# First projections: queries and gate of two tiles as seven half products, and another order of a tile

## The chip, the cores and the metric

One core of a Trainium2 chip runs the whole program. The metric is the device time of one execution in microseconds, the median of several runs. All data are 32-bit floats.

## The reference

Two layers follow each other. The change lies in the first one, in its input projection. Cut to that:

```python
h = _rmsnorm(x, g_pre) * (1.0 + scale[:, None]) + shift[:, None]
proj = h @ w_in                                  # 2048 x 1024 @ 1024 x 3072
aq, ak, av, ag, rkv, rg, gq, gkk, gv, gg = jnp.split(proj, ...)   # aq, ag: 512 wide
attn = _sliding_window_attention(aq, ak, av, sinks) * jax.nn.silu(ag)
rkv = rkv + (_shift(rkv) - rkv) * mu_rkv
xw = h + (h_prev - h) * mu_w                     # tanh(xw @ w1) @ w2: decay "w"
xa = h + (h_prev - h) * mu_a                     # (xa @ a1) @ a2:     rate "a"
gk = log_sigmoid((h @ gk1) @ gk2 + gk_b) / 16    # its running sum is stored
```

Two of the ten parts are of interest: the queries `aq` and the attention's gate `ag`. Each is 512 channels of h times a 1024 x 512 block of `w_in`.

## The kernel before, in words

The program has several stages one after the other, with a barrier of all engines between them. The first is `first_projections` (L132). It walks over 2048 tokens in 16 tiles of 128 (`tile_pairs`, L79): a loop of seven turns whose body holds two tiles (`tile.b` 0 and 1), and a last pair written out. For each tile it makes all projections of h, and stores them as one row of 3712 columns per token in DRAM (`stage1`). A barrier closes it, and the mixers (from L642 on) read `stage1`.

Each engine has its own program, and semaphores tie them. TensorE (L299 to L406) does in each tile, in this order:

- `channels` (L321, matmul at L325) makes a block of 128 channels by 128 tokens from 8 matmuls of 128 columns each. Three such blocks are k, gq, gk (bank 3); then the lora products of w and a (L345, from the shifted sums xm); then six blocks rk and v (banks 4 and 5).
- `tokens` (L328, matmul at L331) makes av, rg and gk1 (bank 6, `av_rg_proj`), then gv and gg, 512 columns wide (bank 0, `gv_gg_proj`).
- The w and a products (L368), the transpose of gk1_tok (L372), four blocks of q (bank 2), the gate matmul (L381, waits `gk1T_ready`), six transposes of mixT (L386), eight transposes of the next x (`turn_x`, L307, waits `xn_ready`), and four blocks of ag (bank 7).

A matmul of 32-bit floats stands in the trace as two instructions, so four blocks of eight matmuls are 64 of them.

ScalarE copies banks to `st`, the tile's staging buffer (two of them, `st[:, 0]` and `st[:, 1]`). In its order: lora (L459), bank 3, gk1_tok, av, the sigmoid of rg (L467), gv and the sigmoid of gg (L469, L470), the sigmoid of w and a (L472, waits `wa_taken`), then `norm_x` of the next tile (L413 Square, GpSimd's three small steps at L277 to L279, L415 the scaled copy, which makes `xn_ready`), then q, rkv, the next h, the gate's Exp and Ln, and last the sigmoid of ag (L487). An ACT_TABLE_LOAD comes where the function changes.

VectorE copies rkv and mixes it (L570 to L576), multiplies rg by its sigmoid (L581, waits `rg_sigmoid`), gg by its own (L583, waits `gg_sigmoid`), adds the constants to w and a (L586, L587, `wa_taken`), copies gk1T (L589, `gk1T_ready`), treats the gate (L592 to L595), takes the next h (L500), makes the shifted sums xm for the next tile (`shift_tokens`, L509 to L513, into xn and xm_a), scans the gate (L605) and multiplies ag (L624). Both engines take their instructions strictly in the order written.

GpSimd does only the small steps of `norm_x` in this stage, and in the last tile some products for the mixers (L290 to L297). SyncE loads the weights at the start (first the modulation's weights `ada_w`, then `w_in` in the order k, rkv, gk1, rg, gv, q, x of tile 2, ag), stores each tile with one DMA, and loads x one tile ahead.

Of the kernel before, what the change touches and what calls it, by code (L numbers as in the profile page):

```python
# [131 lines left out]
def first_projections(nc, A, arena, w_rest, tables, stage1, keep, const, ahead):  # L132
# [5 lines left out]
    with ExitStack() as ctx:  # L138
# [35 lines left out]
        place = lambda c: moved[c] if c in moved else c + GK1 if c >= C_GQ else c  # L174
        w_in = lambda k, a, e: w_head[:, k, a:e] if k < W_HEAD else w_rest[:, k - W_HEAD, a:e]
        with nc.Block() as block:
            @block.sync
            def _(sp):
# [46 lines left out]
                for c in range(2):  # L225
                    fetch_ada(c)
                for tile in tile_pairs(sp):
                    i, n = tile.t, tile.n
# [16 lines left out]
                    if tile.more:  # L245
                        sp.dma_start(stage1[bass.ds(i * P, P), :], st[:, tile.b, :]).then_inc(S[f"stage_stored{tile.b}"], 16)
                    else:
                        sp.dma_start(stage1[bass.ds(i * P, P), M_SG:M_SG + 512], st[:, tile.b, M_SG:M_SG + 512]).then_inc(S[f"stage_stored{tile.b}"], 16)
                    if isinstance(i, int) and i == TILES - 2:
                        sp.wait_ge(S["chunk_used"], 2)  # L250
# [2871 lines left out]
```

## Time and profile before

| | |
|---|---|
| median of 3 runs | 3576.78 us (3574.77 to 3579.02) |
| the profiled execution's own time | 3580.01 us |
| its span in the profile | 3578.2 us |
| mean granted clock of TensorE | 0.99 |
| busy over the span | PE 97%, DVE 55%, ACT 45%, POOL 20% |
| DMA | 407.93 MB, 31% of 16 engines in the main queue |

Busy shares are of the whole program. `first_projections` is its first 813 us. A view of the profile by windows tells the busy time of each engine in a stretch and the granted clock (1.00 is 2.4 GHz, 0.50 is 1.2 GHz). The timeline tells each instruction's start and length, with the idle time before it in square brackets and what ended it. Matmuls are pipelined: in a dense row the next starts before the modelled end of the one before, so the time of a piece of work is read from start to start.

### The profile page before, as it was taken

To read this page: it belongs to the slowest core of one execution; us is meant where nothing else is said; L and a number is where in the kernel's file an instruction comes from. 1 tells how busy PE (TensorE), PEld (TensorE's weight loads), DVE (VectorE), ACT (ScalarE), POOL (GpSimd) and SP (SyncE) were. 2 spreads that over 40 slices of the span, in tenths; PEclk is the share of its full clock that TensorE was granted. 3 is DMA by queue.
4 is the path that set the end of the run, shared out by engine and by line. 5 is a ranking of instruction groups with operands and counts; after the bars stand their busy time and mean duration, and the time that the engine had idled before them with its cause. 6 is when DMAs were issued, how large, how long until landed. Compare 5 with 4: busy or idle time off the path is not lost. (4 is left out here: it accounts for less than half of the span.)

```text
span 3578.2 us, 70731 instructions
## 1 busy us (share of the span) xinstructions
PE 3463.6 (97%) x28420; PEld 2680.8 (75%) x28420; DVE 1956.2 (55%) x4847; ACT 1624.9 (45%) x3703; POOL 704.5 (20%) x948
## 2 busy tenths in 40 slices
PE   6999999997999999989999999999999999999999
PEld 5888988885666666668787788777887677666676
DVE  5233323335777777624688778666676434444442
ACT  2222333224444444411777666877773433333340
POOL 0000000004444444310000000221110232223320
PEclk9999999997999999999999999999999999999999
DMA  9111111115122222151111114333334455555553
GB/s 312 61 48 54 54 54 54 52 66 153 71 77 77 79 88 90 59 166 59 52 55 53 53 53 163 122 110 126 107 106 176 171 200 182 215 217 218 206 184 121
DMA packets 181977, 407.93 MB, mean 114 GB/s; under 512 B 38320, under 2 KB 120256, under 8 KB 161600
## 3 DMA queue, kind: packets, MB, share of 16 engines
q1 hardware_dynamic: 173264, 394.65, 31.0%
q0 software_dynamic: 2016, 7.34, 0.5%
q8 instruction: 191, 3.13, 0.3%
q10 hardware_dynamic: 6416, 2.08, 0.2%
q14 instruction: 90, 0.74, 0.1%
HBM read 292.87 MB, written 111.15 MB: 113 GB/s over the span
## 5 line engine op out<-in xcount | busy, mean ns | idle before, releaser
L2901 ACT ACTIVATE at_pT<-at_bank 128x512 f32<-128x512 f32 (+3 forms) x320 | 154.3, 531 | 516.3 <-PE at_bank L2750 516.1
L2048 PEld LDWEIGHTS p_bank<-p_hT,w_in_rest 128*128 128x128 f32 x3072 | 345.5, 192 | 14.9 <-issue 12.4
L2048 PE MATMUL p_bank<-p_hT,w_in_rest 128*128 128x128 f32 x3072 | 350.2, 276 | 2.1 <-DVE p_st L2332 1.3
L325 PE MATMUL p_bank<-p_hT,w_in_rest 128*128 128x128 f32 x2720 | 349.2, 275 | 0.0
L325 PEld LDWEIGHTS p_bank<-p_hT,w_in_rest 128*128 128x128 f32 x2720 | 326.4, 192 | 0.0
L2169 ACT ACTIVATE p_r<-p_acc,p_mid 128x384 f32<-128x384 f32 (+13 forms) x224 | 292.9, 1308 | 60.5 <-DVE p_acc L2359 56.2
L2039 PE MATMUL p_bank<-arena,p_hT 128*128 128x512 f32 (+2 forms) x768 | 242.0, 467 | 1.3 <-ACT p_hT L2163 1.3
L2229 ACT ACTIVATE p_r<-p_bank,ahead_rows 128x512 f32<-128x512 f32 (+3 forms) x304 | 167.9, 634 | 156.0 <-PE p_bank L2142 144.0
L325 PE MATMUL p_bank<-p_hT,arena 128*128 128x128 f32 x1632 | 228.9, 276 | 4.2 <-ACT p_hT L421 2.9
L2347 DVE SCALAR_TENSOR_TENSOR p_acc<-p_r,ahead_rows,p_acc 128x512 f32<-128x512 f32 (+3 forms) x266 | 173.0, 704 | 102.4 <-ACT p_r L2229 100.0
L2130 PE MATMUL p_bank<-p_hTg,arena 128*128 128x256 f32 x1024 | 226.7, 381 | 1.7 <-ACT arena L2191 1.7
L2130 PE MATMUL p_bank<-p_hTg,w_in_rest 128*128 128x256 f32 x1024 | 228.2, 381 | 0.0
L2130 PEld LDWEIGHTS p_bank<-p_hTg,w_in_rest 128*128 128x128 f32 x1024 | 192.7, 190 | 42.0 <-issue 15.9
L2130 PEld LDWEIGHTS p_bank<-p_hTg,arena 128*128 128x128 f32 x1024 | 193.2, 190 | 39.5 <-issue 13.2
L2922 DVE CUSTOM_DVE_ANT_0 at_s<-at_bank,at_bias 128x512 f32<-128x512 f32 (+3 forms) x304 | 170.6, 613 | 94.1 <-PE at_bank L2737 91.7
L325 PEld LDWEIGHTS p_bank<-p_hT,arena 128*128 128x128 f32 x1632 | 204.7, 192 | 7.8 <-issue 4.5
L2039 PEld LDWEIGHTS p_bank<-arena,p_hT 128*128 128x128 f32 x768 | 142.4, 191 | 89.4 <-issue 69.2
L2365 DVE TENSOR_SCALAR_CACHE_REDUCE p_tie<-p_acc,p_mid 128x384 f32<-128x384 f32 (+13 forms) x126 | 186.3, 1479 | 13.8 <-ACT p_mid L2171 9.8
L2750 PEld LDWEIGHTS at_bank<-ident,at_s 128*128 128x128 f32 x1088 | 122.2, 142 | 44.6 <-issue 36.5
L2895 ACT ACTIVATE at_s<-at_s,at_nm 128x640 f32<-128x640 f32 (+15 forms) x128 | 152.5, 1199 | 3.5 <-DVE at_nm L2927 3.3
L2750 PE MATMUL at_bank<-ident,at_s 128*128 128x128 f32 x1088 | 150.3, 278 | 3.7 <-ACT at_pT L2901 3.7
L277 POOL TENSOR_TENSOR arena<-arena 128x1 f32<-128x1 f32 x16 | 3.0, 189 | 723.1 <-ACT p_xn L413 723.1
(483 smaller groups left out, 6584.9 us busy)
## 6 DMA issues: line engine op xcount, KB each, us to landing
arena<-combined SPq DMA_DIRECT2D x98, 1024.0 KB, 4.7
stage<-p_st SPq DMA_DIRECT2D x15, 1856.0 KB, 5.9
arena<-stage SPq DMA_DIRECT2D x15, 1856.0 KB, 7.5
at_rest<-stage SPq DMA_DIRECT2D x16, 1280.0 KB, 8.4
stage<-x_or_pr SPq DMA_DIRECT2D x128, 128.0 KB, 1.8
combined<-p_hT SPq DMA_DIRECT2D x16, 896.0 KB, 4.2
p_ada<-in_ada_w SPq DMA_DIRECT2D x8, 1024.0 KB, 9.2
p_xt<-in_x SPq DMA_DIRECT2D x16, 512.0 KB, 3.3
```

The source lines that it names most:

```text
L325: last = mm(out, w_in(k, at, at + P), hT[:, k, 1:P + 1], start=(k == 0), stop=(k == KD - 1))
L2039: last = mm(bank[:, 0:width], hTs[:, n % 2, k, :], weights(k, c, c + width), start=(k == 0), stop=(k == KD - 1))
L2048: last = mm(bank[:, m * P:(m + 1) * P], weights(k, c + m * P, c + (m + 1) * P), hTs[:, n % 2, k, :], start=(k == 0), stop=(k == KD - 1))
L2130: last = mm(gate_bank[:, 0:2 * P], weights(k, c, c + P), hTg[:, g % 2, k, :], start=(k == 0), stop=(k == KD - 1))
L2169: ch.link(f(flat(r[:, :, :])[:, 0:L], acc[:, slot.buf_a, 0:L], ACT.Sign, scale=-1.0, bias=m, accum_out=tally[:, 0:1]))
L2229: f(r[:, q, 0:width_], FRONT[q][:, 0:width_], ACT.Relu, scale=wi[:, slot.a, head:head + 1]).then_inc(S["relu_done"], 1)
L2347: last = stt(part, r[:, q, 0:width_], sgn, part, ALU.mult, ALU.add)
L2365: ch.link(ts(tie[:, 0:L], acc[:, slot.buf_b, 0:L], m[:, 0:1], 0.0, ALU.is_ge, ALU.add, accum_out=cnt[:, 0:1]))
L2750: last = tr(TURNED[j % 2][:, e * P:(e + 1) * P], s[:, step % 2, g, at + e * P:at + (e + 1) * P], ident[:, :])
L2895: f(s[:, step % 2, g, 0:w], s[:, step % 2, g, 0:w], ACT.Exp, scale=-1.0, bias=nm[:, n % 2, h:h + 1], accum_out=den[:, n % 2, h:h + 1]).the ...
L2901: f(flat(pT[:, g, at // P:(at + wide) // P, :]), TURNED[j % 2][:, 0:wide], ACT.Copy).then_inc(S["pT_taken"], 1)
L2922: v.tensor_tensor_reduce(out=s[:, step % 2, g, at:at + w], in0=FRONT[front_of(j) + g][:, 0:w], in1=bias_of(n)[:, at:at + w], scale=HEAD ** ...
```

## The change

Queries and gate of two tiles are computed together in the second tile of each pair. With the two tiles' h as a 2 x 2 block matrix (tokens of either tile, either half of the 1024 inputs) and the weights as another (q and ag, either half), seven products of half the depth and four blocks each stand for eight (Strassen's scheme in Winograd's form). A product is 16 matmuls in banks 2 and 7 by turns. Sums of weights (S1, S2, S4, and one over the ag weights) are made once by GpSimd, sums of h (T1 to T4, in the buffers xn and xm_a) once per pair, also by GpSimd. VectorE combines the products in `take`, 8 additions or copies of 512 columns per pair, and the sigmoid of ag and its product follow for both tiles at the pair's end, on ScalarE and VectorE. The copy of q on ScalarE falls away.

The order of a tile changes with it. The lora matmuls stand behind rkv. In the first tile of a pair (b = 0) gv and gg are made last, behind `turn_x`; in the second (b = 1) they stay where they were, and the products stand at the places 1, 2 | gate | 6, 7 | transposes | 3 | turn_x | 4, 5. In b = 1 `norm_x` of the next tile waits for product 7, which reads xn. A tile's store is two DMAs, and q and ag of a pair are stored by two more. The modulation's gate is loaded and summed in four quarters instead of two halves: one at the start, and all of them summed in the last pair instead of at the end of tile 15.

The diff, cut to its core (SyncE, then GpSimd, TensorE, ScalarE and VectorE; a line of "..." marks what is left out, and 16 leading blanks are cut):

```diff
+def fetch_gate_part(e):
+    sp.dma_start(gate_part, ada_src[:, :, 2 * D + e * 256:2 * D + (e + 1) * 256]).then_inc(S["part_loaded"], 16)
...
-for c in range(2):
-    fetch_ada(c)
+fetch_gate_part(0)
...
+    for c, e in others:
+        sp.dma_start(stage1[bass.ds(i * P, P), c:e], st[:, tile.b, c:e]).then_inc(S[f"stage_stored{tile.b}"], 16)
+    if tile.b == 1:
+        sp.wait_ge(S["pair_staged"], tile.turn + 1)
+        sp.dma_start(pair_columns(stage1[bass.ds(i * P - P, P), 0:2 * M_SG]), pair_columns(st[:, 0, 0:2 * M_SG])).then_inc(S["pair_stored"], 16)
+        sp.dma_start(pair_columns(stage1[bass.ds(i * P, P), 0:2 * M_SG]), pair_columns(st[:, 1, 0:2 * M_SG])).then_inc(S["pair_stored"], 16)
...
+def weight_sums():
+    pool.wait_ge(S["first_added"], 2)
+    pool.wait_ge(S["q_weights"], 16 * A_KV * KD)
+    pool.wait_ge(S["ag_weights"], 16 * A_KV * KD)
+    at = place(C_AG)
+    for k in range(4):
+        q0, q1, ag0, ag1 = w_in(k, 0, 512), w_in(4 + k, 0, 512), w_in(k, at, at + 512), w_in(4 + k, at, at + 512)
+        ch.link(pool_tt(S1[:, k, :], ag0, ag1, ALU.add))
+        ch.link(pool_tt(S2[:, k, :], S1[:, k, :], q0, ALU.subtract))
+        pool_tt(S4[:, k, :], q1, S2[:, k, :], ALU.subtract)
+        last = pool_tt(ag0, q0, ag0, ALU.subtract)
+    last.then_inc(S["weights_summed"], 1)
...
+def h_sums(turn):
+    n = 2 * turn + 2
+    pool.wait_ge(S["hT_act"], n)
+    pool.wait_ge(S["hT_dve"], n)
+    pool.wait_ge(S["k_lora_proj"], n)
+    b11, b21, b12, b22 = (hTs[:, e, 4 * k:4 * k + 4, 1:P + 1] for e in range(2) for k in range(2))
+    ch.link(pool_tt(T1, b12, b11, ALU.subtract))
+    pool_tt(T3, b22, b12, ALU.subtract)
+    ch.link(pool_tt(T2, b22, T1, ALU.subtract))
+    pool_tt(T4, T2, b21, ALU.subtract).then_inc(S["h_summed"], 1)
...
+x_norm(2)
+weight_sums()
...
+    if tile.b == 0:
+        h_sums(tile.turn)
+    if not isinstance(tile.t, int):
+        x_norm(tile.n + 2)
...
+        if spot >= 2:
+            pe.wait_ge(S["prod_taken"], 7 * tile.turn + spot - 1)
+        bank = B[(2, 7)[spot % 2]]
+        for c in range(4):
+            for k in range(4):
+                last = mm(bank[:, c * P:(c + 1) * P], left(k)[:, c * P:(c + 1) * P], right[:, k, :], start=(k == 0), stop=(k == 3))
...
         last = channels(B[3][:, at * P:(at + 1) * P], c)
-    pe.wait_ge(S["xm_ready"], n)
-    pe.wait_ge(S["lora_loaded"], 64)
-    for k in range(KD):
-        for e in range(2):
-            half = slice(64 * e, 64 * e + 64)
-            last = mm(B[3][half, 3 * P:4 * P], lora_w[:, k, half], xms[e][:, k, :], start=(k == 0), stop=(k == KD - 1))
-    last.then_inc(S["k_lora_proj"], 1)
     pe.wait_ge(S["tok_taken"], i)
     pe.wait_ge(S["rkv_weights"], 64)
...
     last.then_inc(S["v_proj"], 1)
+    pe.wait_ge(S["xm_ready"], n)
+    pe.wait_ge(S["lora_loaded"], 64)
+    for k in range(KD):
...
     tokens(B[6][:, 0:P], C_AV, P)
     tokens(B[6][:, P:P + 256 + GK1], C_RG, 256 + GK1).then_inc(S["av_rg_proj"], 1)
-    pe.wait_ge(S["gv_weights"], 32)
-    tokens(B[0][:, :], C_GV, 512).then_inc(S["gv_gg_proj"], 1)
+    if tile.b == 1:
+        gv_gg(B[0])
     pe.wait_ge(S["lora_ready"], n)
-    pe.wait_ge(S["dve_staged"], i)
+    if tile.b == 0:
+        pe.wait_ge(S["prod_taken"], 7 * tile.turn)
     for e in range(2):
         half = slice(64 * e, 64 * e + 64)
         last = mm(B[7 if e else 1][:, 0:R_W], loraT[half, :], wa2[half, :], start=True, stop=True)
     pe.wait_ge(S["gk1_taken"], n)
     pe.wait_ge(S["raw_taken"], n)
     tr(B[5][0:GK1, 2 * P:3 * P], gk1_tok[:, :], ident[:, :]).then_inc(S["gk1_turned"], 1)
-    pe.wait_ge(S["q_taken"], i)
-    pe.wait_ge(S["q_weights"], 16 * A_KV * KD)
...
-        last = channels(B[2][:, c * P:(c + 1) * P], c * P)
...
+    if tile.b == 1:
+        pe.wait_ge(S["gg_taken"], i)
+        pe.wait_ge(S["q_weights"], 16 * A_KV * KD)
+        product(1)
+        pe.wait_ge(S["wa_taken"], n)
+        product(2)
     pe.wait_ge(S["gk1T_ready"], n)
...
     mm(B[3][:, 0:P], gk2[:, :], gk1T[:, :], start=True, stop=True).then_inc(S["gate_proj"], 1)
...
+    if tile.b == 1:
+        pe.wait_ge(S["weights_summed"], 1)
+        pe.wait_ge(S["h_summed"], tile.turn + 1)
+        product(6)
+        product(7)
     pe.wait_ge(S["mix_ready"], n)
...
     last.then_inc(S["rkv_turned"], 1)
+    if tile.b == 1:
+        product(3)
+        pe.wait_ge(S["gg_taken"], n)
+    pe.wait_ge(S["wa_taken"], n)
     if tile.more:
-        pe.wait_ge(S["gg_taken"], n)
-        pe.wait_ge(S["wa_taken"], n)
         turn_x(n + 1)
...
-    for c in range(4):
-        last = channels(B[7][:, c * P:(c + 1) * P], C_AG, c * P)
...
+    if tile.b == 1:
+        product(4)
+        product(5)
+    else:
+        gv_gg(B[2])
...
+    if tile.b == 1:
+        take_gv_gg(B[0]).then_inc(S["gg_sigmoid"], 1)
     act.wait_ge(S["wa_taken"], n)
     f(out(M_WA, M_GQ), out(M_WA, M_GQ), ACT.Sigmoid)
     if tile.more:
+        if tile.b == 1:
+            act.wait_ge(S["prod_done"], 7 * tile.turn + 4)
         norm_x(n + 1, n)
-    act.wait_ge(S["q_proj"], n)
-    f(out(M_Q, M_K), B[2][:, :], ACT.Copy).then_inc(S["q_taken"], 1)
...
+    if tile.b == 0:
+        take_gv_gg(B[2]).then_inc(S["gg_sigmoid"], 1)
...
+        for e in range(2):
+            act.wait_ge(S["prod_taken"], 7 * tile.turn + 6 + e)
+            f(gated[e], st[:, e, M_SG:M_SG + 512].rearrange("p (k t) -> p k t", t=P), ACT.Sigmoid).then_inc(S["ag_sigmoid"], 1)
...
+    if q == 1:
+        last = v.tensor_copy(q1, bank)
+    elif q == 2:
+        last = tt(q0, bank, q1, ALU.add)
+    elif q == 7:
+        last = tt(ag1, bank, q1, ALU.add)
+    elif q == 4:
+        last = tt(ag0, ag1, bank, ALU.subtract)
+    else:
+        if q == 5:
+            tt(ag1, bank, ag1, ALU.add)
+        last = tt(q1, bank, q1, ALU.add)
+    last.then_inc(S["prod_taken"], 1)
...
+    ch.link(tt(gz[:, 0, :], gz[:, 0, :], gz[:, 1, :], ALU.subtract))
+    ch.link(ts(gz[:, 0, :], gz[:, 0, :], 1.0 / 16.0, None, ALU.mult))
+    v.tensor_tensor_scan(out(M_GB, M_GV), ones[:, :], gz[:, 0, :], 0.0, ALU.mult, ALU.add).then_inc(S["scanned"], 1)
+    dve.wait_ge(S["gg_taken"], n)
+    dve.wait_ge(S["scanned"], n)
+    dve.sem_inc(S["dve_staged"], 1)
+    if tile.b == 1:
+        take(tile.turn, 4)
+        take(tile.turn, 5)
+        if tile.more:
+            shift_tokens(n + 1, hTs[:, 0])
+        for e in range(2):
+            dve.wait_ge(S["ag_sigmoid"], 2 * tile.turn + 1 + e)
+            ag = st[:, e, M_SG:M_SG + 512].rearrange("p (k t) -> p k t", t=P)
+            if e == 0:
+                ch.link(tt(ag, ag, gated[e], ALU.mult))
+            else:
+                tt(ag, ag, gated[e], ALU.mult).then_inc(S["pair_staged"], 1)
     if not tile.more:
```

## Rows read from the trace of the kernel before

**Rows 1.** Windows: length, busy (x) of PE, PEld, DVE, ACT, POOL, PEclk, DMA, GB/s

```profile
100.00:795.00 695.00, 695.00 (x5401) 611.57 (x5400) 220.98 (x646) 204.14 (x396) 13.03 (x42) 1.00 0.12 50
```

**Rows 2.** Timeline of TensorE in the fourth tile. Columns: start us, us, engine line op

```profile
207.91 2.74 PE L331 MATMUL p_bank<-arena,p_hT 128*128 128x512 f32 x6
...
214.87 0.70 PE L368 MATMUL p_bank<-p_wa,p_loraT 64*128 64x256 f32 x4
...
215.62 0.83 PE L325 MATMUL p_bank<-p_hT,arena 128*128 128x128 f32 x6
...
222.86 0.48 PE L381 MATMUL p_bank<-p_gk1T,p_gk 16*128 16x128 f32 x2
223.28 0.87 PE L386 MATMUL p_bank<-ident,arena 128*128 128x128 f32 x6
223.99 1.04 PE L307 MATMUL p_bank<-ident,p_xn 128*128 128x128 f32 x8
224.86 0.83 PE L325 MATMUL p_bank<-p_hT,arena 128*128 128x128 f32 x6
...
232.00 0.83 PE L325 MATMUL p_bank<-p_hT,arena 128*128 128x128 f32 x6
```

**Rows 3.** Timeline, third tile: TensorE's rg matmuls end, ScalarE goes on

```profile
160.19 2.74 PE L331 MATMUL p_bank<-arena,p_hT 128*128 128x512 f32 x6
...
160.75 1.28 ACT L467 ACT_TABLE_LOAD   x1
162.04 0.38 ACT L467 ACTIVATE p_st<-p_bank 128x256 f32<-128x256 f32 x1
```

**Rows 4.** Timeline of VectorE, fourth tile: sum of w, copy of gk1T two instructions later

```profile
216.01 0.41 DVE L586 TENSOR_TENSOR p_st<-p_bank,p_wa 128x256 f32<-128x256 f32 x1
...
216.68 0.27 DVE L589 COPY p_gk1T<-p_bank 16x128 f32<-16x128 f32 x1
```

**Rows 5.** Timeline of ScalarE, fourth tile: sigmoid of w and a, norm of the next x

```profile
216.79 0.63 ACT L472 ACTIVATE p_st<-p_st 128x512 f32<-128x512 f32 x1 [1.15 <-DVE p_st L587]
217.33 1.04 ACT L413 ACTIVATE p_xn<-p_xt 128x1024 f32<-128x1024 f32 x1
...
219.66 1.15 ACT L415 ACTIVATE p_xn<-p_xt,arena 128x1024 f32<-128x1024 f32 x1 [1.20 <-POOL arena L279]
```

**Rows 6.** Groups by line, 0 to 900 us: the table load ahead of the rg sigmoid

```profile
L467 ACT ACT_TABLE_LOAD x7 | 9.0, 1283 | 0.0
```

**Rows 7.** Timeline of TensorE, first tile: start, lora, rkv; waits in square brackets

```profile
38.11 1.01 PE L325 MATMUL p_bank<-p_hT,arena 128*128 128x128 f32 x6 [2.93 <-ACT p_hT L421]
...
45.29 0.32 PE L345 MATMUL p_bank<-p_xn,p_lora_w 128*64 128x128 f32 x1
...
48.51 0.91 PE L325 MATMUL p_bank<-p_hT,arena 128*128 128x128 f32 x6 [1.25 <-DMA w_in_rest<-in_w_in]
```

**Rows 8.** Windows around an idle TensorE, columns as in rows 1

```profile
38.90:42.20 3.30, 3.30 (x18) 3.30 (x17) 3.27 (x12) 1.28 (x1) 0.00 (x0) 0.50 1.06 388
2714.90:2717.90 3.00, 0.00 (x0) 0.00 (x0) 0.00 (x0) 0.76 (x2) 0.00 (x0) 1.00 0.31 108
2718.40:2728.40 10.00, 9.07 (x30) 5.66 (x28) 3.78 (x18) 5.12 (x12) 0.00 (x0) 0.50 0.99 331
```

**Rows 9.** Timeline of SyncE's queue and of GpSimd: last gate weights, a large product

```profile
70.85 5.46 SPq L222 DMA_DIRECT2D w_in_rest<-in_w_in  x10
...
828.08 2.35 POOL L845 TENSOR_TENSOR b_cT<-b_G,b_r_masks 128x1024 f32<-128x1024 f32 x1 [3.09 <-DMA b_alibi<-in_k_alibi]
```

**Rows 10.** Timeline, end of the stage: VectorE, GpSimd, TensorE

```profile
805.00 0.42 DVE L617 TENSOR_TENSOR arena<-arena,ahead_rows 128x256 f32<-128x256 f32 x1
...
806.68 1.02 POOL L293 TENSOR_TENSOR arena<-arena 128x4 f32<-128x4 f32 x1 [3.47 <-DVE arena L620]
...
809.85 0.22 POOL L297 TENSOR_SCALAR ahead_chunk_of<-ahead_chunk_of 128x2 f32<-128x2 f32 x1
...
812.92 1.19 PE L945 MATMUL b_banks<-arena,ahead_sums 128*128 128x256 f32 x2 [5.55 <-PEq L51]
```

More of the change, by code:

```diff
@@ L244, in _ @@
                     sp.wait_ge(S["dve_staged"], n)
[L245 to L250, printed above, removed]
-                        sp.dma_start(gate_row, row(A["ada_b"][0:1, 2 * D:3 * D])).then_inc(S["rows_loaded"], 16)
-                        sp.dma_start(np_row, row(A["norm_post"][0:1, :])).then_inc(S["rows_loaded"], 16)
+                    for c, e in others:
[4 more added lines that the diff above has]
+                        sp.dma_start(pair_columns(stage1[bass.ds(i * P, P), 0:2 * M_SG]), pair_columns(st[:, 1, 0:2 * M_SG])).then_inc(S["pair_stored"], 16)
                 sp.wait_ge(S["ahead_scaled"], 1)
@@ L567, in _, with gate_gg @@
                     out = lambda a, b: st[:, tile.b, a:b]
+                    def gate_gg(bank):
+                        dve.wait_ge(S["gg_sigmoid"], n)
+                        tt(out(M_SG + 768, M_SG + 1024), bank[:, 256:512], out(M_SG + 768, M_SG + 1024), ALU.mult).then_inc(S["gg_taken"], 1)
+                    if isinstance(tile.t, int):
+                        chunk(0 if tile.b == 0 else 3)
+                    if tile.b == 0:
+                        dve.wait_ge(S["pair_staged"], tile.turn)
                     ch.link(v.tensor_copy(rkvT[:, :, 0:1], rkvT[:, :, P:P + 1]))
@@ L589, in _ @@
                     v.tensor_copy(gk1T[:, :], B[5][0:GK1, 2 * P:3 * P]).then_inc(S["gk1T_ready"], 1)
+                    if tile.b == 1:
+                        take(tile.turn, 1)
+                        take(tile.turn, 2)
                     dve.wait_ge(S["gate_proj"], n)
@@ L595, in _ @@
                     ch.link(ts(gz[:, 0, :], gz[:, 0, :], 0.0, None, ALU.min))
+                    if isinstance(tile.t, int) and tile.b == 0:
+                        chunk(1)
+                    if tile.b == 1:
+                        take(tile.turn, 6)
+                        take(tile.turn, 7)
+                        take(tile.turn, 3)
                     if tile.more:
@@ L622, in _ @@
                         tt(heads(kk), heads(kk), spread(lengths[:, 4:8].unsqueeze(2), [P, 4, HEAD]), ALU.mult).then_inc(S["kk_made"], 1)
-                    dve.wait_ge(S["act_staged"], n)
-                    tt(out(M_SG, M_SG + 512), B[7][:, :], out(M_SG, M_SG + 512), ALU.mult).then_inc(S["dve_staged"], 1)
-                    if isinstance(tile.t, int) and tile.t == TILES - 2:
-                        for c in range(2):
-                            chunk(c)
+                    if isinstance(tile.t, int) and tile.b == 0:
+                        chunk(2)
                     ch.start_over()
```

123 lines of the change are left out of this document (78 added, 45 removed).

## The prediction

> **What bounds the kernel now.** I read the slices of the page first: the stage that changes is the first 813 us. The windows from 100 to 795 us then show TensorE busy for 695.00 of 695 us at granted clock 1.00, VectorE for 221 and ScalarE for 204, and the DMA engines at a share of 0.12 [rows 1]. So the stage is TensorE's alone, and in the steady part none of its waits costs anything. A matmul taken away is worth its full time, and a wait that opens costs its full length. The timeline of one tile tells both: what a piece of TensorE's work takes, and how much of it lies between a result and its reader. The reader is to see there that two large pieces, gv/gg (207.91 to 214.87, 6.96 us) and q (215.62 to 222.86), lie between the av/rg matmuls and the gate matmul [rows 2]. Nothing waits today because they fill that stretch.
>
> **What is removed.** Four blocks of eight matmuls take from 224.86 to 232.00 us, 7.14 us or 0.223 us per matmul [rows 2]. Per pair, q and ag were 4 x 32 = 128 matmuls and become 7 x 16 = 112 of the same shape. 16 x 0.223 = 3.57 us, times 8 pairs: **-28.6 us**. The stage spends 16 x 7.14 x 2 = 228 us on them, so this is its eighth.
>
> **What opens in the first tile of a pair.** There gv/gg goes behind turn_x, and q is gone. From E, where the last av/rg matmul is issued, TensorE has only w and a with the small transpose (214.87 to 215.62, 0.75 us), the gate matmul (0.42), six transposes (0.71), and then turn_x [rows 2]. The two results it needs come over other engines, each in its written order:
> - gk1T_ready. ScalarE ends the rg sigmoid at E+2.2: in the third tile E is 160.19, a table load runs from 160.75 to 162.04, the sigmoid takes 0.38 [rows 3]. VectorE multiplies rg (0.1 us later), then w, a and the copy at a pitch of 0.34 us (216.01 to 216.68 for two of them), the copy taking 0.27 [rows 4]: 2.3 + 3 x 0.34 + 0.27 = E+3.6. With a tenth for the semaphore TensorE goes on at E+3.7, but is through at E+0.75. Wait: 2.95 us.
> - xn_ready. wa_taken comes with the end of a's sum, E+2.3 + 2 x 0.34 + 0.41 = E+3.4. The sigmoid of w and a, GpSimd's steps and the scaled copy take 219.66 + 1.15 - 216.79 = 4.0 us [rows 5], so turn_x starts at E+7.6. TensorE gets there at 3.7 + 0.42 + 0.71 = E+4.8. Wait: 2.8 us.
>
> Together 5.7 us, more than the pair saves. The load ahead of that sigmoid is counted 7 times [rows 6]: it is the loop's first tile, and the last pair, written out, has none, so 1.28 us less. 7 x 5.7 + 4.4 = **+44.3 us**. If the compiler no longer put that load there, all eight would wait 4.4: 9 us less, my lower bound. A rule of the Trainium skill (ScalarE: Activation LUTs, What ACT_TABLE_LOAD costs) adds a drain of some 1.4 us to each switch of table. The row shows 1.29 us from the load's start to the sigmoid's. By the page the sum would be 7 x 1.4 = 10 us more; the row decides.
>
> **The clock.** After an idle 2.93 us at the stage's start TensorE resumed at 38.11 [rows 7], and the granted clock was 0.50 (1.2 GHz) from 38.9 to 42.2 although the engine was busy throughout [rows 8]. Half of those 3.3 us is lost: 1.7. After 3.00 idle us at 2714.9 it was 0.50 for 10 us of nearly busy engine [rows 8], up to 5 us lost. The idle 1.25 us before 48.51 [rows 7] left it at 1.00. The new stretch is 2.95 idle, 1.1 light, 2.8 idle, so nearer to the first two. I take 1.7 a tile, as the work behind it is the same dense kind: 8 x 1.7 = **+13.6 us**; ends 0 and +40.
>
> **The second tile of a pair.** gv/gg and product 1 (3.57) cover wa_taken; product 2 covers gk1T. h_sums starts when the lora matmuls are through, and gv/gg (6.96) and two products alone are 14 us before product 6. GpSimd's price I bound by its 128x1024 product of 2.35 us [rows 9]: at 512 columns between 1.2 and 2.35, so four sums take 5 to 10 us, hidden. norm_x waits for product 7 and then needs 2.33 + 1.15 + some 0.3 us = 3.8 [rows 5], against 0.71 + 3.57 = 4.3 for the transposes and product 3: hidden with half a microsecond to spare. `take` (8 passes of about 0.7 us) stands one product behind a product of 3.57 us on VectorE, which is busy a third of the time. shift_tokens and the two late ag products lie in front of the next tile's rkv, and the lora matmuls behind rkv, so xm_ready is early. Product switches wait at most a tenth of a microsecond each as other semaphores do (222.76 computed, 222.86 seen in rows 2), perhaps half of the six per pair: 8 x 0.3 = **+2.4 us** (0 to 4.8).
>
> **Once.** In the first tile the lora matmuls filled part of the wait for the rkv weights; they run from 45.29 to 47.26, then TensorE stood 1.25 us and went on at 48.51 [rows 7]. Behind rkv they come on top: **+1.9 us**. The weight sums: the last ag weights are issued by 76.3 us [rows 9]; 16 sums of 1.2 to 2.35 us take 19 to 38 us. Product 6 of the second tile comes near 120 us, with h_sums still to go. At 1.3 us a sum, the value I take, they end at 105 to 110 us: nothing. At the upper bound 10 us are late.
>
> **The end.** DMA of q and ag, and GpSimd's ahead steps, now follow the last pair's `take`. Before, the last matmul ended 5.55 us ahead of the next stage's first at 812.92. VectorE's step at 805.00, GpSimd's at 806.68 and its last at 809.85 + 0.22 are a chain of 5.1 us that lay beside the ag matmuls [rows 10]. Now it starts after two adds, a sigmoid and a product, 3 us behind the last matmul: 8.1 - 5.5 = **+2.6 us** (0 to 4). The DMA queue: two more stores a pair on SyncE, which stands in pair_staged until about 9 us into the next tile; its next duty is the x load late in that tile. Nothing. The quarters of the gate (1 MB each at a DMA share of 0.12) are fetched and summed by VectorE beside the last pair: nothing, unless VectorE's cover goes; they replace sums of the same size.
>
> **Sum.** -28.6 + 44.3 + 13.6 + 2.4 + 1.9 + 2.6 = **+36 us**. On the profiled execution's own 3580.0 us that is 3616; it lies 3.2 us above the median of 3576.8, which I predict: 3576.8 + 36 = **3613 us**.
>
> **Rivals.**
> - The same waits, but the clock stays at 1.00, because 1.1 us of work cuts the idle time in two: 3599. For it, no row shows a fall after less than 2.9 idle us; against it, the light piece is small.
> - The clock stays low for longer, as at 2718: 5 us a tile, 3613 + 26 = 3639.
> - GpSimd ends the weight sums late: 3623. For it, the product of rows 9; against it, the time to 120 us.
> - Other side: the chain over ScalarE and VectorE in the first tile is hidden, so that the saved matmuls count: 3577 - 28.6 + 6.9 = 3555. Its point is the wait per first tile, clock included: all else sums to -21.7 us, so below 2.7 us the kernel gains. It would need both norm_x to start ahead of wa_taken and the gate matmul to come later. For it, no such wait shows today and the saving is certain; against it, ScalarE reaches norm_x only behind the sigmoid of w and a in its written order.
> - The waits shrink to about 3 us, no difference: 3577.
>
> **How the numbers follow.** Forecast 0.5, clock stays 0.2, clock longer 0.1, sums late 0.05, other side 0.1, no difference 0.05. A measurement of this kernel tells some 0.2%, 7 us, from no change. Faster 0.1, same 0.05, slower 0.85. The range leaves out the last two and half of the long clock: 3585 (table load gone and most of the clock's term, 3613 - 9 - 13.6 - 5) to 3636.
>
> **What would show it.** In the profile after, in every first tile of a pair: TensorE idle before the gate matmul (released by VectorE's copy of gk1T) by 2.95 us and before turn_x (released by ScalarE's scaled copy) by 2.8, without load 1.7 and 2.8; 0.50 in the clock at the start of gv/gg; each pair some 4 us longer than before (5.7 + 1.7 + 0.3 - 3.6). In the second tiles, dense matmuls, and no wait for h_summed. The mixers start some 36 us later than 812.9. If the waits before the gate matmul and turn_x are missing or under 2.7 us in all, the forecast is wrong; if they are there and the clock is 1.00, its term is.

## The result and the profile after

The change made the kernel **slower**, by 1.1%: 3616.11 us, the median of four runs (3614.65 to 3619.31), against 3576.48 for the kernel before beside them. The ratio is 1.0109, with a 95% interval of 1.0097 to 1.0122: +39.6 us where +36 was forecast, 3616 where 3613 was. The profiled execution took 3619.31 us (before 3580.01).

The page first: the busy row, and the granted clock in 40 slices of 90 us.

```profile
PE 3460.1 (96%) x28164; PEld 2670.4 (74%) x28164; DVE 2046.5 (57%) x4927; ACT 1615.8 (45%) x3687; POOL 764.0 (21%) x996
...
PEclk9999999997999999999999999999999999999999
```

TensorE has 256 instructions fewer, the 128 matmuls that the change saves. Its clock row reads digit for digit as in the page of before: a fall of a few microseconds vanishes in a slice of 90, and so do the waits. The windows show both. Columns as in rows 1: length, busy of TensorE, weight load, VectorE, ScalarE, GpSimd, then the granted clock, DMA share, GB/s.

```profile
100.00:830.00 730.00, 698.12 (x5277) 607.15 (x5276) 295.33 (x734) 199.19 (x390) 56.57 (x78) 0.97 0.15 56
170.90:177.60 6.70, 1.71 (x11) 1.00 (x9) 2.05 (x7) 4.26 (x7) 0.94 (x3) 0.79 0.00 0
175.00:181.40 6.40, 4.02 (x13) 2.72 (x12) 1.66 (x7) 3.88 (x10) 0.94 (x3) 0.50 0.25 82
```

In the stage's steady part TensorE is busy for 698.12 of 730 us at clock 0.97, where it had been 695.00 of 695 at 1.00 [rows 1]. The two short windows show where: 1.71 us of work in 6.7 us, and behind it a stretch at clock 0.50 although gv/gg runs there densely. The timeline of TensorE in a first tile (b = 0) gives the two waits:

```profile
170.21 0.70 PE L435 MATMUL p_bank<-p_wa,p_loraT 64*128 64x256 f32 x4
170.84 0.28 PE L439 MATMUL p_bank<-ident,p_gk_tok 128*16 128x128 f32 x1
173.78 0.48 PE L449 MATMUL p_bank<-p_gk1T,p_gk 16*128 16x128 f32 x2 [2.66 <-DVE p_gk1T L711]
...
177.65 1.97 PE L351 MATMUL p_bank<-ident,p_xn 128*128 128x128 f32 x8 [2.38 <-ACT p_xn L489]
179.41 3.82 PE L375 MATMUL p_bank<-arena,p_hT 128*128 128x512 f32 x6
```

The gate matmul starts 3.57 us behind the first w/a product, and turn_x 7.44. Both waits name the releaser of the forecast: VectorE's copy of gk1T and ScalarE's scaled copy. From turn_x on the same 8 transposes take 1.76 us instead of 0.87 [rows 2]: half the clock.

In a second tile (b = 1) nothing waits. From 119.34 to 139.34 the row is dense:

```profile
119.34 0.83 PE L393 MATMUL p_bank<-p_hT,arena 128*128 128x128 f32 x6
...
122.69 3.96 PE L393 MATMUL p_bank<-p_hT,w_in_rest 128*128 128x128 f32 x34
126.58 0.48 PE L449 MATMUL p_bank<-p_gk1T,p_gk 16*128 16x128 f32 x2
126.99 3.84 PE L393 MATMUL p_bank<-p_xn,p_ada 128*128 128x128 f32 x32
...
134.90 3.74 PE L393 MATMUL p_bank<-p_hT,p_ada 128*128 128x128 f32 x32
138.47 1.04 PE L351 MATMUL p_bank<-ident,p_xn 128*128 128x128 f32 x8
```

Two products take 7.24 us (119.34 to 126.58), so one is 3.57 with a seam of 0.05 to 0.1, and product 3 takes 3.57 (134.90 to 138.47). Product 6 at 126.99 waits neither for the sums of weights nor for h_sums.

How long a pair is, VectorE's copy of rk tells, once per tile (line 570 before, 692 after). Its timeline, with the mixing behind it:

```profile
200.13 0.69 DVE L692 COPY p_rkvT<-p_bank 128x512 f32<-128x512 f32 x1 [8.73 <-PE p_bank L369]
...
205.08 4.70 DVE L698 SCALAR_TENSOR_TENSOR arena<-arena,p_rkvT 128x128 f32<-128x128 f32 x6
...
258.54 0.69 DVE L692 COPY p_rkvT<-p_bank 128x512 f32<-128x512 f32 x1 [4.22 <-PE p_bank L369]
...
263.57 1.67 DVE L698 SCALAR_TENSOR_TENSOR arena<-arena,p_rkvT 128x128 f32<-128x128 f32 x6
...
299.29 0.69 DVE L692 COPY p_rkvT<-p_bank 128x512 f32<-128x512 f32 x1 [8.73 <-PE p_bank L369]
```

A pair is 299.29 - 200.13 = 99.16 us. The eight starts in the first tiles of pairs give 99.7, 99.3 and 99.2, then 99.0 to 99.1. The kernel before had these copies at 199.16 and 294.60: 95.44 us. So a pair is 3.6 us longer; the forecast said some 4.

The stage's start and its end, the places where the forecast was off:

```profile
49.12 1.62 PE L369 MATMUL p_bank<-p_hT,arena 128*128 128x128 f32 x6 [3.94 <-DMA w_in_rest<-in_w_in]
...
62.94 0.32 PE L419 MATMUL p_bank<-p_xn,p_lora_w 128*64 128x128 f32 x1
...
64.84 0.94 PE L375 MATMUL p_bank<-arena,p_hT 128*128 128x128 f32 x6
```

```profile
846.62 1.02 POOL L337 TENSOR_TENSOR arena<-arena 128x4 f32<-128x4 f32 x1 [22.93 <-DVE arena L767]
```

```profile
851.47 1.19 PE L1089 MATMUL b_banks<-arena,ahead_sums 128*128 128x256 f32 x2 [9.23 <-PEq L51]
```

TensorE waits 3.94 us for the rkv weights, and then the six blocks take 13.7 us (49.12 to about 62.8) instead of 10.8 [rows 7], because the clock was at 0.50 behind that wait, to about 55.5 us. At the end, TensorE is idle 9.23 us before the next stage, where it was 5.55 [rows 10].

**The ledger.** The next stage starts at 851.47 instead of 812.92: +38.55 us.

| part | forecast | measured | how |
|---|---|---|---|
| first tile's start | +1.9 | +5.5 | av/rg matmuls at 64.84, before 59.30 |
| seven looped pairs | +28.9 | +26.3 | periods summed |
| last pair | +2.8 | +3.1 | av/rg matmuls of its first tile to the last matmul: 759.18 to 842.24, before 727.38 to 807.37 |
| end | +2.6 | +3.7 | 9.23 - 5.55 |
| all | +36 | +38.6 | 851.47 - 812.92 |

(The forecast's pair is 5.7 + 1.7 + 0.3 - 3.57 = 4.13 us, its last one 2.8.) The rest of the program is another 0.8 us longer, within what runs differ by.

### The profile page after: what moved, and what is told of

Its sections match the earlier page's. It is cut to its first block and busy times, and to the rows that moved or that the text cites. A ratio compares the mean times of both kernels' runs of the same rounds, so it can differ in the third digit from the quotient of the medians.

```text
span 3617.5 us, 70606 instructions
## 1 busy us (share of the span) xinstructions
PE 3460.1 (96%) x28164; PEld 2670.4 (74%) x28164; DVE 2046.5 (57%) x4927; ACT 1615.8 (45%) x3687; POOL 764.0 (21%) x996
## 5 line engine op out<-in xcount | busy, mean ns | idle before, releaser
L2192 PEld LDWEIGHTS p_bank<-p_hT,w_in_rest 128*128 128x128 f32 x3072 | 345.4, 192 | 14.0 <-issue 12.4
L2192 PE MATMUL p_bank<-p_hT,w_in_rest 128*128 128x128 f32 x3072 | 350.0, 276 | 1.3 <-DVE p_st L2476 1.3
L369 PE MATMUL p_bank<-p_hT,w_in_rest 128*128 128x128 f32 x1440 | 187.1, 278 | 0.0
L369 PEld LDWEIGHTS p_bank<-p_hT,w_in_rest 128*128 128x128 f32 x1440 | 175.1, 195 | 0.0
L2881 PE MATMUL at_bank<-KT,at_qT 64*128 64x512 f32 (+3 forms) x608 | 137.5, 562 | 0.0
L2906 PE MATMUL at_bank<-at_pT,VC 128*64 128x128 f32 x2176 | 133.5, 276 | 0.1
L2906 PEld LDWEIGHTS at_bank<-at_pT,VC 128*64 128x64 f32 x2176 | 118.1, 137 | 18.5 <-issue 14.3
```

The costliest lines, as they stand in the source:

```text
L369: last = mm(out, w_in(k, at, at + P), hT[:, k, 1:P + 1], start=(k == 0), stop=(k == KD - 1))
L2192: last = mm(bank[:, m * P:(m + 1) * P], weights(k, c + m * P, c + (m + 1) * P), hTs[:, n % 2, k, :], start=(k == 0), stop=(k == KD - 1))
L2881: last = mm(FRONT[front_of(j) + g][:, 0:w], qT_of(n)[rows, c, :], KT[rows, at:at + w], start=True, stop=True)
L2906: last = mm(OUT[64 * g:64 * g + 64, c * P:(c + 1) * P], VC[:, kt, 64 * g:64 * g + 64], pT[:, g, kt, :], start=(kt == 0), stop=(kt == ORDER ...
```

## The experiments

Theory: in every first tile of a pair two results come late to TensorE (gk1T after the load of ScalarE's table, xn after the sigmoid of w and a), and behind the idle time the clock falls. Rivals: the clock has another cause; one wait alone carries the cost; it is GpSimd's new work that costs; the products themselves cost more than their matmuls. The nine kernels are the changed kernel with the edit shown, some with the edit of an earlier one too, as the text says. Ratios are to the kernel before, run beside them (medians 3578.6 for warm, no_load, norm_early and fill, 3577.4 for fill_calm, lora_first, extra and best, 3577.8 for warm_no_load).

### warm: fill both waits with matmuls that nobody reads

Two blocks of 8 matmuls go into bank 0, which is free there; the outputs don't change.

```diff
 tr(B[5][0:GK1, 2 * P:3 * P], gk1_tok[:, :], ident[:, :]).then_inc(S["gk1_turned"], 1)
+if tile.b == 0:
+    channels(B[0][:, 0:P], C_AK)
...
+if tile.b == 0:
+    channels(B[0][:, 0:P], C_AK)
 pe.wait_ge(S["wa_taken"], n)
```

> The changed kernel with 16 needless matmuls in every first tile of a pair, 8 behind the transpose of gk1_tok and 8 ahead of turn_x, into bank 0, which nobody reads before turn_x overwrites it (the outputs stay the reference's). Each batch is 1.8 us long and lies inside a wait of 2.7 and 2.4 us. Theory (waits plus a fall of the granted clock behind them, some 1.5 us a pair): the waits shrink but gk1T and xn arrive when they did, so the time changes only by the clock's part: granted clock 1.00 in every pair, 3616 - 12 = 3604. Rival (the clock's fall costs nothing that the waits don't hide, or it falls anyway): 3616. Rival (the matmuls are in the way): 3616 to 3630.

Measured: 3600.63 us, ratio 1.006 [1.0044, 1.0077]; the theory's 3604 is 3 us off. TensorE's timeline and its window:

```profile
167.50 0.70 PE L435 MATMUL p_bank<-p_wa,p_loraT 64*128 64x256 f32 x4
...
171.07 0.48 PE L451 MATMUL p_bank<-p_gk1T,p_gk 16*128 16x128 f32 x2 [0.88 <-DVE p_gk1T L715]
...
174.95 1.09 PE L351 MATMUL p_bank<-ident,p_xn 128*128 128x128 f32 x8 [0.80 <-ACT p_xn L493]
```

```profile
100.00:780.00 680.00, 668.65 (x5208) 588.49 (x5208) 278.30 (x703) 194.39 (x376) 49.73 (x71) 1.00 0.15 56
```

The gate matmul still starts 3.57 us behind the first w/a product and turn_x 7.45, so the chain over the other engines is what it was. Only the idle time is gone, all but 0.88 and 0.80 us, and with it the low clock: 1.00 over the loop. Pairs are 97.45 us (156.49 to 253.94 for the copy of rk). So **1.6 us of a pair are the clock's** (99.06 - 97.44; forecast 1.7). Over 8 pairs this is 13 us of the 15.5 between the medians. In the profiles another 1.4 us lie in the very first tile, which the edit doesn't touch ahead of its av/rg matmuls (at 63.41 us, not 64.84): the wait for the rkv weights was 3.01 us here and the stretch at half clock behind it 3.4 us long, not 3.94 and 6.8.

### no_load: no table load in front of the sigmoid of rg

A sigmoid of one column ahead of the tanh of the lora part brings the table earlier, into time when TensorE doesn't wait.

```diff
+if tile.b == 0:
+    ch.link(f(loraT[0:64, 0:1], B[3][0:64, 3 * P:3 * P + 1], ACT.Sigmoid))
 f(loraT[0:64, :], B[3][0:64, 3 * P:4 * P], ACT.Tanh)
```

> The changed kernel with one sigmoid of one column ahead of the tanh in every first tile, so that the table that both need is loaded there and no load stands between av/rg and the rg sigmoid. Theory: gk1T and xn come 1.28 us earlier in each of the seven tiles of the loop, 3616 - 9 = 3607, first wait 1.4 us instead of 2.7. By the page on the activation tables, with a drain of some 1.4 us at each switch, it would be 3616 - 19 = 3597. Rival (the rg sigmoid is not on the chain, a DMA or TensorE's own queue is): 3616.

Measured: 3614.03 us, ratio 1.0099 [1.0082, 1.0116]. A miss: 2 us gained (4 if each kernel is set beside the before of its own session) where the theory gave 9.

```profile
167.70 0.70 PE L435 MATMUL p_bank<-p_wa,p_loraT 64*128 64x256 f32 x4
...
169.87 0.48 PE L449 MATMUL p_bank<-p_gk1T,p_gk 16*128 16x128 f32 x2 [1.26 <-DVE p_gk1T L713]
...
173.74 1.97 PE L351 MATMUL p_bank<-ident,p_xn 128*128 128x128 f32 x8 [2.58 <-ACT p_xn L489]
```

```profile
173.00:180.00 7.00, 6.26 (x14) 3.64 (x15) 4.02 (x12) 5.65 (x10) 0.00 (x0) 0.52 0.25 75
```

The wait itself shrank as the theory says, from 2.66 to 1.26 us: the gate matmul starts 2.17 us behind the first w/a product, not 3.57. But the pair is 98.94 us (156.69 to 255.63), 0.1 shorter than in the changed kernel, not 1.4. The stretch at 0.50 comes once per pair and lasts 6.8 us as before, but it lies elsewhere. In the changed kernel it runs from 174.8 to 181.5 us, and its first 2.9 us are wait; here it runs from 172.8 to 179.7, only 0.9 of it ahead of turn_x, and the rest lies on the transposes and gv/gg. So what the edit gave, the clock took. That needed a test of its own:

### warm_no_load: the same edit where the clock stays up

Both edits together, the first block of dummies cut to 4 matmuls, since the first wait is shorter.

> The kernel of the run warm (needless matmuls in both waits of a first tile, so that the clock stays at 1.00) with the table load moved as in the run no_load; the first batch is 4 matmuls, 0.9 us, to fit the shorter wait. In the run no_load the first wait shrank by 1.4 us in each pair, yet the pair took 98.98 us instead of 99.06 and the time fell by 3 us instead of 9. Theory (the load's 1.28 us was worth its full length, and the clock's later fall took it back): with the clock at 1.00 the pair goes from 97.44 to 96.2 us, and the time is 3601 - 9 = 3592. Rival (another result is late anyway and the load was never worth more than 0.1 us a pair): pairs of 97.4, 3600. By the page on the activation tables, a drain of 1.4 us would go with it: pairs of 94.8, 3582.

Measured: 3591.49 us, ratio 1.0037 [1.0023, 1.0051]. VectorE's copy of rk comes at 154.24 and 250.28, a pair of 96.04 us, 1.4 less than with warm alone. In TensorE's timeline:

```profile
165.26 0.70 PE L435 MATMUL p_bank<-p_wa,p_loraT 64*128 64x256 f32 x4
...
167.42 0.48 PE L452 MATMUL p_bank<-p_gk1T,p_gk 16*128 16x128 f32 x2 [0.36 <-DVE p_gk1T L718]
...
171.29 1.09 PE L351 MATMUL p_bank<-ident,p_xn 128*128 128x128 f32 x8 [0.80 <-ACT p_xn L494]
```

So the table load is worth 1.4 us per looped pair when the clock stays at 1.00, and 0.1 when it doesn't: with 7 loads 9.8 us expected from the pairs, 9.1 measured against warm. The load's row is 1.28 us and the sigmoid starts 1.30 behind its start; the chain shortened by 1.40. The Trainium skill (ScalarE: Activation LUTs, What ACT_TABLE_LOAD costs) puts a switch of table at 1.28 us and a drain of some 1.4, which makes an estimate of 2.7 us a pair. The trace doesn't agree: half of that.

### norm_early: take away the wait of turn_x alone

```diff
 f(out(M_K, M_V), B[3][:, 0:P], ACT.Copy).then_inc(S["bank3_taken"], 1)
+if tile.b == 0:
+    norm_x(n + 1, n)
...
-if tile.more:
-    if tile.b == 1:
-        act.wait_ge(S["prod_done"], 7 * tile.turn + 4)
+if tile.more and tile.b == 1:
+    act.wait_ge(S["prod_done"], 7 * tile.turn + 4)
     norm_x(n + 1, n)
```

> The changed kernel with norm_x of the next tile moved, in the first tile of a pair, from behind the sigmoid of w and a to right behind the copies of bank 3, ahead of the wait for av/rg. Theory: xn is there in time, turn_x follows the transposes at E+4.7 instead of E+7.4, so 8 x 2.7 = 21 us less, 3595; the first wait of 2.7 us stays. If the clock falls only because two waits follow each other, 12 us more go, 3583; the timeline tells. Rival (the chain over ScalarE is not what holds turn_x): 3616.

Measured: 3600.74 us, ratio 1.0063 [1.0046, 1.008]. Both expectations were too low.

```profile
173.76 0.79 PE L449 MATMUL p_bank<-p_gk1T,p_gk 16*128 16x128 f32 x2 [2.66 <-DVE p_gk1T L712]
...
175.81 1.91 PE L351 MATMUL p_bank<-ident,p_xn 128*128 128x128 f32 x8
177.52 4.09 PE L375 MATMUL p_bank<-arena,p_hT 128*128 128x512 f32 x6
```

The second wait is gone, turn_x follows at once. But **one wait of 2.66 us is enough for the clock to fall**: the transposes and the matmuls behind it run at half speed. Pairs are 96.3 or 97.7 us, with a low stretch of 3.4 or of 6.8 us. The last pair, without the table load, has a single wait of 1.25 us, and the clock was at 0.50 for 3.4 us behind that too:

```profile
752.90 0.48 PE L449 MATMUL p_bank<-p_gk1T,p_gk 16*128 16x128 f32 x2 [1.25 <-DVE p_gk1T L712]
...
754.00:757.00 3.00, 3.00 (x13) 2.48 (x12) 2.96 (x10) 1.54 (x4) 0.00 (x0) 0.50 0.00 0
```

And in the very first tile ScalarE, now earlier at norm_x, stood for x of tile 2, and TensorE behind it for 6.57 us. This is an edit whose cost at the start nobody had priced.

### fill: norm_early, and useful work in the other wait

gg's 256 columns go ahead of the gate matmul, only gv stays behind turn_x. No dummies.

```diff
 tr(B[5][0:GK1, 2 * P:3 * P], gk1_tok[:, :], ident[:, :]).then_inc(S["gk1_turned"], 1)
+if tile.b == 0:
+    pe.wait_ge(S["gv_weights"], 32)
+    tokens(B[2][:, 256:512], C_GV + 256, 256)
...
 else:
-    gv_gg(B[2])
+    tokens(B[2][:, 0:256], C_GV, 256).then_inc(S["gv_gg_proj"], 1)
```

> norm_x early as in the run norm_early, and in the first tile gg (256 columns) made between the transpose of gk1_tok and the gate matmul, with only gv left behind turn_x. Theory: the first tile's loss was all in its two waits and the clock behind them, so TensorE has no idle time from the second tile on, a pair takes 95.4 - 3.6 + 0.2 = 92.0 us instead of 99.1, and the time is 3616 - 8 x 7.0 = 3560, below the kernel before by 16 us. Rival (the seven products themselves cost more than their matmuls: bank changes, GpSimd beside VectorE, the sums of weights): pairs of 93 to 95.4 us, 3568 to 3587. Rival (gv alone is too short a cover for the next h): a wait of 1 us at each second tile, 3568.

Measured: 3568.76 us (ten runs), ratio 0.9974 [0.9965, 0.9984]: **faster than before**, though 9 us short of the 3560 expected.

```profile
110.00:780.00 670.00, 669.54 (x5280) 605.70 (x5279) 284.93 (x719) 196.23 (x383) 51.84 (x74) 1.00 0.16 59
```

```profile
74.30 0.28 PE L439 MATMUL p_bank<-ident,p_gk_tok 128*16 128x128 f32 x1 [2.87 <-ACT p_gk_tok L550]
...
102.96 0.42 PE L419 MATMUL p_bank<-p_xn,p_lora_w 128*64 128x128 f32 x1 [3.31 <-DVE p_xm_a L604]
...
170.66 0.70 PE L435 MATMUL p_bank<-p_wa,p_loraT 64*128 64x256 f32 x4
...
171.40 1.46 PE L375 MATMUL p_bank<-arena,p_hT 128*128 128x256 f32 x6
...
174.95 0.48 PE L452 MATMUL p_bank<-p_gk1T,p_gk 16*128 16x128 f32 x2
...
176.08 1.04 PE L351 MATMUL p_bank<-ident,p_xn 128*128 128x128 f32 x8
```

In the steady part TensorE is busy for 669.54 of 670 us at clock 1.00. The gate matmul comes 4.29 us behind the first w/a product, the chain needs 3.57, and nothing waits. Pairs are 251.60 - 159.64 = 91.96 us: 3.48 less than before, the whole saving but a tenth. Of the missing 9 us, 8.0 lie in the first pair (99.94 us by the copies of rk, not 91.96): 2.87 us for the x of tile 2, 3.31 us in the second tile, where the lora matmuls wait for VectorE's shifted sums, and 1.7 us for 3.4 us at half clock behind the latter. Behind the 2.87 us the clock stayed at 1.00. Why those sums were late, VectorE's timeline tells, in the changed kernel as well:

```profile
83.77 10.39 DVE L598 SCALAR_TENSOR_TENSOR p_xn<-p_xm_a,arena,p_hT 128x128 f32<-128x128 f32 x8
94.08 8.47 DVE L600 SCALAR_TENSOR_TENSOR p_xm_a<-p_xm_a,arena,p_hT 128x128 f32<-128x128 f32 x8
```

Eight steps take 10.39 and 8.47 us, beside GpSimd's sums of weights (80.04 to 101.9, sixteen, mostly of 1.27 to 1.32 us), where they take 2.19 otherwise.

### fill_calm: the sums of weights wait until xm of tile 2 is there

```diff
 x_norm(2)
+pool.wait_ge(S["xm_ready"], 2)
 weight_sums()
```

> The kernel of the run fill, with GpSimd's sums of weights started only when the second tile's shifted sums xm are ready. In the run fill, VectorE's 16 scalar_tensor_tensor steps for them took 18.8 us instead of 4.3 while GpSimd made its two-input sums, and TensorE stood 3.3 us for xm in the second tile, with a fall of the clock behind it. Theory (the two engines disturb each other where both read two operands from SBUF): the steps take 4.3 us again, the wait and the fall go, 3569 - 5 = 3564; the sums end near 110 us, in time for product 6 near 120. Rival (the steps are slow for another reason, the weights' DMA): they stay slow, 3569. Rival (the sums are now late): a wait ahead of product 6, 3569 or more.

Measured: 3564.96 us (eight runs, one at 3575.54, the others 3563.91 to 3565.42), ratio 0.9968 [0.9958, 0.9978]; 3564 expected.

```profile
85.31 2.19 DVE L603 SCALAR_TENSOR_TENSOR p_xn<-p_xm_a,arena,p_hT 128x128 f32<-128x128 f32 x8
87.41 2.19 DVE L605 SCALAR_TENSOR_TENSOR p_xm_a<-p_xm_a,arena,p_hT 128x128 f32<-128x128 f32 x8
...
89.85 1.25 DVE L748 TENSOR_TENSOR p_gz<-p_gz 128x128 f32<-128x128 f32 x1
```

The same sixteen steps take 2.19 and 2.19 us, and the lora matmuls don't wait. With the sums of weights moved, the next VectorE instructions get the slow treatment: the row at 89.85 takes 1.25 us, 0.27 in the changed kernel. So it is GpSimd's work beside it that slows VectorE, and it matters only where VectorE's result is due.

That the time came out as expected was in part luck. The wait and the fall in the second tile are gone, 5.0 us. But TensorE got to the x of tile 2 earlier in this profile (av/rg at 62.65 us, 65.07 in fill), and that x did not come earlier with it: the wait for it grew from 2.87 to 4.81 us, and this time the clock fell behind it, for 6.8 us. The stage's end moved by 2.8 us (803.27 to 800.46), 2.4 of which lie ahead of the first av/rg matmuls, where the edit changes nothing. What the slow sums cost as a whole isn't shown by this pair of runs; the steps' times and the wait are.

### lora_first: the lora matmuls back ahead of rkv

The block of the lora matmuls moves as it is, in both tiles.

```diff
+pe.wait_ge(S["xm_ready"], n)
+pe.wait_ge(S["lora_loaded"], 64)
+for k in range(KD):
...
 pe.wait_ge(S["tok_taken"], i)
 pe.wait_ge(S["rkv_weights"], 64)
...
-pe.wait_ge(S["xm_ready"], n)
-pe.wait_ge(S["lora_loaded"], 64)
-for k in range(KD):
```

> The changed kernel with the lora matmuls put back ahead of rkv in every tile. Theory: in the first tile of a pair xm_ready comes some 7.5 us after the tile's start (take(5), then shift_tokens of 5.6 us), TensorE is there after 5.4, so seven waits of about 2.2 us are added, 15 us; the very first tile gets back the 1.9 us of its lora matmuls and the clock's fall behind its wait of 3.9 us, some 5 us. 3616 + 10 = 3626. Rival (xm is early anyway, the move was worth nothing): 3611. Rival (the added wait makes the clock fall a second time per pair): 3636.

Measured: 3637.38 us, ratio 1.017 [1.0154, 1.0185], some 21 us worse than the change as it is. The rival's number (3636) was nearer, but not its reason: no second fall of the clock per pair is seen, it stayed at 1.00 behind the added waits of 1.48 us. From the second pair on a pair is 100.3 to 101.9 us, some 2 us longer than in the changed kernel, by the wait and by stretches at half clock that are 6.8 or 10.2 us long. The first pair is 13.4 us longer, mostly by this in its second tile:

```profile
97.45 0.47 PE L411 MATMUL p_bank<-p_xn,p_lora_w 128*64 128x128 f32 x1 [7.82 <-DVE p_xm_a L600]
```

7.82 us for xm, with half the clock behind it (0.42 us a matmul instead of 0.27): the slow VectorE again. Moving the lora matmuls behind rkv, which the forecast booked as a cost of 1.9 us, is what keeps this off TensorE's path.

### extra: product 5 made twice

The same bank is written twice with the same values.

```diff
-for c in range(4):
+for c in [*range(4)] * (2 if q == 5 else 1):
```

> The changed kernel with the 16 matmuls of product 5 made twice (the second time over the first, same result). It is the eighth product, so to say, put back. Theory (the second tile of a pair is bound by TensorE alone and a product costs its 3.57 us): 8 x 3.57 = 28.6 us more, 3645. Rival (the second tile waits for take, for GpSimd's sums or for x anyway, and some of the product is hidden): less, down to 3616. Rival (a product costs more than its matmuls): 3650 and more.

Measured: 3640.65 us, ratio 1.0175 [1.0159, 1.019].

```profile
242.69 7.31 PE L393 MATMUL p_bank<-p_xm_a,p_ada 128*128 128x128 f32 x64
249.84 0.83 PE L369 MATMUL p_bank<-p_hT,arena 128*128 128x128 f32 x6
```

The doubled product takes 7.15 us (242.69 to 249.84), and the second tile 61.99 us (200.56 to 262.55) instead of 58.41: +3.58. A product is worth its 16 matmuls, no more and no less. The whole came 4.1 us under 8 x 3.57 = 28.6. In this profile the very first tile was quicker: its av/rg matmuls start at 60.92 us, not 64.84, since the wait for the rkv weights was 2.20 us and the clock stayed at 1.00 behind it. That is not the edit's doing.

### best: fill_calm, and the first pair and the end mended

The x of tile 2 is loaded before the weights of q, and VectorE's steps for the mixers stand ahead of the last part of `take`.

```diff
 fetch_weights("gv", (C_GV, IN1))
+sp.wait_ge(S["xn_ready"], 1)
+sp.dma_start(xt[:, :], A["x"][0][P:2 * P, :]).then_inc(S["x_loaded"], 16)
 for k in range(KD):
...
+if not tile.more:
+    dve.wait_ge(S["ahead_loaded"], 16 * 5)
...
 if tile.b == 1:
     take(tile.turn, 4)
```

> As fill_calm, with two more moves: the x of tile 2 is loaded ahead of the q weights, since norm_x early waited for it in the first tile (TensorE stood 2.9 us), and VectorE's steps for the mixers stand ahead of take(4) in the last tile, since the last matmul of the stage lay 9.2 us ahead of the next stage instead of 5.5. Theory: 3564 - 3 - 2.5 = 3558. Rival (the stage's end is set by the last two stores): 3561. Rival (q weights 1.3 us later stop something in the first pair): 3561 or more.

Measured: 3557.41 us (3552.64 to 3561.49, five runs), ratio 0.9938 [0.9924, 0.9952]: 20 us faster than the kernel before and 59 faster than the change.

```profile
100.00:780.00 680.00, 679.55 (x5350) 613.90 (x5349) 291.24 (x730) 201.61 (x389) 58.60 (x79) 1.00 0.16 59
```

TensorE is busy for 679.55 of 680 us at clock 1.00, now from the first pair on (91.96 us, copies of rk at 90.54 and 182.50). The idle time at the end shrank only from 9.2 to 8.6 us. GpSimd's last step for the mixers ends at 783.9 us here, 8 us ahead of the next stage at 791.91, while the last two stores are issued at 786.16 and 786.58. So that chain does not set the end, and the stores are what is left; whether their order can be bettered is open.

## Why the prediction was right

The sign, the size and the mechanism of the first tile held; the time was 3 us off the forecast. That it is no more is partly luck: by the ledger the parts were off by +3.6 (start), -2.6 (looped pairs), +0.3 and +1.1 (end), so they cancel in part.

- **What is removed** (-28.6): shown. 128 matmuls are gone, a product is 3.57 us by the timeline and 3.58 by doubling it, and in fill and best a pair is 3.5 us shorter than before.
- **What opens in the first tile** (5.7 us a pair): shown. Waits of 2.66 (forecast 2.95) and 1.8 to 2.6 (forecast 2.8) stand in the seven first tiles of the loop; the last one, without table load, has 1.25 (forecast 1.7) and 2.83. Part of the second wait is eaten by transposes at half clock. With the clock's part taken out, a pair is 97.44 - 91.95 = 5.5 us longer than without waits.
- **The clock** (1.7 us a pair): shown by warm, 1.6. The size is in part luck: the forecast took a stretch of 3.3 us, all of it on dense work, where the stretch was 6.8 us and some 3 of it lay on the second wait. The rival that 1.1 us of light work would keep it up fell. That the fall takes some of its 6.8 us from the waits themselves, so that it hides the gain of a shorter wait, was in no rival; no_load showed it.
- **The second tile** (+2.4): three times too dear, 0.1 us a pair by fill and best (3.48 of the 3.57 us are seen). The covers named there (two products for gk1T, GpSimd's sums until product 6) hold.
- **Once** (+1.9): the term that was mis-sized, 5.5 us. The lora matmuls' 1.97 us came on top as forecast, but they no longer filled the wait for the rkv weights, which grew from 1.25 to 3.94; behind it the clock fell, and that cost 2.9 us on the rkv blocks. The other 0.6 us are weights that came later in this execution (49.12, not 48.51). The forecast had taken the clock into account only where the new waits are. It is not the same in each execution: in the profile of extra the wait was 2.20 us and the clock stayed up, in that of warm 3.01, and half as much was lost.
- **The end** (+2.6): 3.7, inside the bounds of 0 to 4. The forecast worked it out along VectorE's and GpSimd's steps for the mixers; best, which took them out of the way, gained only 0.7 us there. So the path was wrong though the size was near: the late stores of q and ag, which the forecast named but gave no term, are the likelier one.
- **GpSimd's work at nothing**: right in the sum, wrong in its reason. The forecast asked only when GpSimd would be through. It did not ask what its work does to VectorE's instructions meanwhile. In the changed kernel the slack of xm covers that; in fill it was a wait of 3.3 us with a fall of the clock behind it, in lora_first a wait of 7.8.
- **The other side's point**: below 2.7 us of wait and clock per first tile the kernel should gain. It holds where it was tried: warm (5.5 us a pair, no fall) and norm_early (2.66 us of wait and the clock on top) are slower than before, fill (none) faster.

So the change isn't a bad idea in itself. It saved the 3.57 us a pair it promises, and lost 7.1 because it took q and gv/gg, which had covered two results, away from the same place. Which of the two covers goes where is worth more than the saved product.

## What to carry to other kernels

On a kernel whose bound engine has no idle time, ask of each piece that is removed or moved which results of other engines came due behind it: the saved matmuls are worth 3.57 us, the cover that they gave was worth 5.5, and the clock 1.6 more. An idle time that opens is best closed with useful work from the same tile (gg's 256 columns here), and to tell the wait from the clock, fill it with work that nobody reads. Before giving GpSimd wide sums, look whether VectorE has something due beside them.
